# Layer kernel on 8 cores: the residual kept transposed on chip, the gates as columns, the weights re-laid, and the opening's loads in a new order

## What was changed

The host lays x with features on partitions and tokens along the row, and cuts each weight into 128 x 128 tiles, so that one column tile (all 8 chunks of k) is 4 KB of f32 in one piece on each partition. On the chip the residual keeps that layout: the down product has the weights stationary and gives features on partitions, so the gate is one number for each partition and goes into the add (`scalar_tensor_tensor`). A norm is now 8 squares on ACT, 7 adds on POOL, one matmul with ones, Ln and Exp on ACT, 8 multiplies on DVE and 8 modulations on ACT; no token is turned any more, by PE or DMA. Own tokens go in four groups of 480, the pieces are 4, 4, 3, 3, 4 and 4 column tiles, and the order of units at the seams of runs 0 and 1 is changed. The first loads are issued ahead of the branch that tells the two kinds of core apart, and the second group's tokens are loaded behind all gate and up tiles of the first piece.

```diff
-PIECES = [(0, 4), (4, 4), (8, 2), (10, 4), (14, 4), (18, 4)]
+WIDE = (PB, PB, PB, PB, X)
+PIECES = [(0, 4), (4, 4), (8, 3), (11, 3), (14, 4), (18, 4)]
...
+    def sequence(self, run):
+        tgs = tuple((self.first_tgs, self.own_tgs, range(self.tbs))[run])
+        plain = lambda qs: [(q, tg) for q in qs for tg in tgs]
+        a, b = NP - 2, NP - 1
+        end = [(a, tgs[0]), (a, tgs[1]), (b, tgs[0]), (b, tgs[1])] + [(q, tg) for tg in tgs[2:] for q in (a, b)]
+        if run == 0:
+            return plain(range(a)) + end
+        if run == 1:
+            return ([(q, tg) for tg in tgs[:-2] for q in (0, 1)] + [(q, tg) for q in (0, 1) for tg in tgs[-2:]]
+                    + plain(range(2, a)) + end)
+        return plain(range(NP))
+
...
+        us = G.norms[N].n / 2400.0
+
+        def steps():
+            for d in range(KC):
+                P.put("sq", N, d)
+                if d:
+                    P.put("acc", N, d)
+                if d % 2:
+                    yield 1.5
+            yield 5.0
+            P.put("ssum", N, us=us)
+            P.put("rms", N)
+            if table is not None:
+                P.put("table", table, N)
+            yield 3.0
+            for d in range(KC):
+                P.put("xn", N, d)
+                P.put("hmod", N, d)
+                if d % 2:
                     yield 1.0
...
     P.put("constants")
-    P.put("rows0")
-    for half in range(2):
+    for c4 in range(4):
         for j in range(2):
-            P.load("blk%d%d" % (j, half), "blk", j, half)
-    for half in range(2):
+            P.load("blk%d%d" % (j, c4), "blk", j, c4)
+    p0 = G.units[0]
+    for j in range(p0.nj):
         for nm in ("wg", "wu"):
-            P.load("%ss%d" % (nm, half), nm, 0, 0, half)
-        if not G.x:
-            P.load("x%d" % (1 + half), "xh", 1 + half)
-        elif half == 0:
-            P.load("x0", "xo", 0)
-    for i in range(4):
-        P.put("sumsq", ("h1", 0), i)
-    P.put("roots", ("h1", 0))
-    for i in range(4):
-        P.put("rowa" if i % 2 else "row", ("h1", 0), i)
-    for i in range(4):
-        P.put("tr0", i, us=8 * 0.056)
-    for half in range(2):
-        for c4 in (2 * half, 2 * half + 1):
-            for j in range(2):
-                mod(j, c4)
-        for c in range(4 * half, 4 * half + 4):
-            P.put("trmodv" if c % 2 else "trmoda", ("h1", 0), c)
+            P.load("%s%d%d" % (nm, p0.s, j), nm, 0, 0, j)
+    P.load("xh1", *(("xo", 0) if G.x else ("xh", 1)))
+    N0 = ("h1", 0)
+    for d in range(KC):
+        P.put("sq", N0, d)
+        if d:
+            P.put("acc", N0, d)
+    P.put("ssum", N0)
+    P.put("rms", N0)
+    P.put("table", "silu", N0)
+    for d in range(KC):
+        P.put("xn", N0, d)
+    for c4 in range(4):
+        for j in range(2):
+            mod(j, c4)
+        for c in (2 * c4, 2 * c4 + 1):
+            P.put("hmod", N0, c)
     if not G.x:
-        P.load("x3", "xh", 3)
+        P.load("xh2", "xh", 2)
+        P.load("xh3", "xh", 3)
+    run_all(load_d(0, 0, p0.s, p0.nj, False))
     P.load("blk2", "blk2", 2)
-    P.load("brow", "brow", 2)
-    run_all(load_d(0, 0, 1, 4, False))
-    n1 = {tg: P.spawn("n1", norm_pe(("h1", tg)), 6.5 if tg == 1 else 0.0) for tg in G.first_tgs[1:]}
+    P.t = 0.0
+    n1 = {tg: norm((0.0, 3.4, 17.0, 28.0)[tg], ("h1", tg)) for tg in G.first_tgs[1:]}
     h2, o1, o2, mods = {}, {}, {}, {}
 
     def gates():
         for c4 in range(4):
             mod(2, c4)
-        run_all(scale_task(0, 0, 4))
...
-                        t = mm(pss[bank][:], hid[u.hb][:, j, t4 * 128:(t4 + 1) * 128], WD[u.s][:, j, hf * 512:(hf + 1) * 512],
-                               j == 0, j == u.nj - 1)
+                        if d == 0 and u.first and u.loaded:
+                            pe.wait_ge(DS["wd%d%d" % (u.s, j)], at["wd", u.run, u.p, j])
+                        t = mm(pss[bank][:, 0:u.n], WD[u.s][:, j, d * 128:(d + 1) * 128], hid[u.hb][:, j, 0:u.n], j == 0, j == u.nj - 1)
...
+                if kind == "ssum":
+                    N, = key
+                    w = norms[N].n
+                    pe.wait_ge(S["acc"], at["acc", N, KC - 1])
+                    if n == 1:
+                        pe.wait_ge(S["memset"], 3)
+                    if small_before[(kind, *key)] is not None:
+                        sem, m = small_before[(kind, *key)]
+                        pe.wait_ge(S[sem], m)
+                    mm(pss[7][:, 0:w], ones_bf[:], accb[:, 0:w], True, True).then_inc(S["ssum"], 1)
...
+                elif kind == "rms":
+                    N, = key
+                    w = norms[N].n
+                    act.wait_ge(S["ssum"], n)
+                    if n > 1:
+                        act.wait_ge(S["xn"], at["xn", sum_before[N], KC - 1])
+                    act.activation(out=rinv[:, 0:w], in_=pss[7][:, 0:w], func=AF.Ln, scale=1.0 / D, bias=cols[:, 56:57]).then_inc(S["lnr"], 1)
+                    act.wait_ge(S["lnr"], n)
+                    act.activation(out=rinv[:, 0:w], in_=rinv[:, 0:w], func=AF.Exp, scale=-0.5).then_inc(S["rms"], 1)
+                elif kind == "table":
+                    act.activation(out=xch[:, 0:1], in_=cols[:, 56:57], func=AF.Silu if key[0] == "silu" else AF.Tanh)
...
+                elif kind == "hmod":
                     N, c = key
...
+                    act.activation(out=h[:, c, :], in_=h[:, c, :], func=AF.Identity, scale=cols[:, m.acol + c:m.acol + c + 1],
+                                   bias=cols[:, m.scol + c:m.scol + c + 1]).then_inc(S["hmod"], 1)
...
+                    tt(out=h_of(N)[:, d, :], in0=x_of(run, tg, d), in1=rinv[:, 0:norms[N].n], op=ALU.mult).then_inc(S["xn"], 1)
...
+                    stt(out=x, in0=pss[down_bank[n]][:, 0:u.n], scalar=gatec[:, li * KC + d:li * KC + d + 1], in1=x, op0=ALU.mult,
+                        op1=ALU.add).then_inc(S["xadd"], 1)
...
-                    tt(out=WD[u.s][:, j, :], in0=WD[u.s][:, j, :], in1=gtrows[:, 2 if run == 2 else 0, :], op=ALU.mult).then_inc(S["scale"], 1)
...
+                    o = u.s * 12288 + 4096 * ("wg", "wu", "wd").index(kind) + j * 1024
+                    pool.dma_start(out=Dw[:, o:o + 1024], in_=ffn_d[u.w][("wg", "wu", "wd").index(kind)][:, u.j0 + j, :]).then_inc(DS[n], 16)
...
+                elif kind == "acc":
+                    N, d = key
+                    w = norms[N].n
+                    pool.wait_ge(S["sq"], at["sq", N, d])
+                    if d > 1:
+                        pool.wait_ge(S["acc"], n - 1)
+                    if d == KC - 1 and sum_before[N]:
+                        pool.wait_ge(S["ssum"], at["ssum", sum_before[N]])
+                    pool.tensor_tensor(out=(accb if d == KC - 1 else accf)[:, 0:w], in0=(sqf[0] if d == 1 else accf)[:, 0:w],
+                                       in1=sqf[d % 2][:, 0:w], op=ALU.add).then_inc(S["acc"], 1)
...
+    def sync_opening(sp):
+        sp.dma_start(out=cact[:], in_=cT_d).then_inc(DS["c0"], 16)
+        for i in range(4):
+            sp.dma_start(out=A[:].bitcast(F32)[:, i * 2 * HB:(i + 1) * 2 * HB], in_=xh_d[:, 0, i * 2 * HB:(i + 1) * 2 * HB]).then_inc(DS["x0t%d" % i], 16)
+        for dst, src in ((gcols[:], gcol_d), (bcol[:], bcol_d), (qk[:, 0:2], qk_d), (cw[:], cw_d), (masks[:], masks_d)):
+            sp.dma_start(out=dst, in_=src).then_inc(DS["const"], 16)
+
+    def gpsimd_opening(pool):
+        for c4 in range(4):
+            for j in range(2):
+                o = c4 * 2048
+                dst = C[:, 8192 + o:10240 + o] if j else Dw[:, o:o + 2048]
+                c = j * KC + 2 * c4
+                pool.dma_start(out=dst, in_=wada_d[:, c:c + 2, :].rearrange("p c n -> p (c n)")).then_inc(DS["blk%d%d" % (j, c4)], 16)
+        for i, nm in enumerate(("wg", "wu")):
+            pool.dma_start(out=Dw[:, 12288 + i * 4096:13312 + i * 4096], in_=ffn_d[0][i][:, 0, :]).then_inc(DS["%s10" % nm], 16)
+
     with nc.Block() as block:
-        def either(behind, first):
+        def either(behind, first, opening=None):
             def body(e):
+                if opening is not None:
+                    opening(e)
                 core = e.partition_id()
                 with e.If(core % 4 == 0):
                     first(e)
...
+def _tiles(w):
+    return np.ascontiguousarray(w.reshape(KC, 128, -1, 128).transpose(1, 2, 0, 3).reshape(128, -1, KC * 128))
+
+
+def _chunks(w):
+    return np.ascontiguousarray(w.reshape(-1, 128, D).transpose(1, 0, 2))
```

More of the change, by code:

```diff
@@ L149, in __init__ @@
         self.loaded = not (run == 1 and q < 2)
[L150 to L153, removed]
+        self.n = geo.width(run, tg)
 MM = 512 / 2400.0
@@ L179, in order_of_work, with norm @@
     NH, HALOS, HALO_N = G.blocks, G.halos, G.halo_n
[L181 to L188, removed]
-                    yield 1.0
[L190 to L196, removed]
+    def norm(delay, N, mid=None, post=None, table="silu"):
+        us = G.norms[N].n / 2400.0
[16 more added lines that the diff above has]
```

(66 more changed lines are left out.)

933 lines of the change are left out of this document (350 added, 583 removed).

## What the kernel has to compute

```python
c_act = jax.nn.silu(c)
mod = c_act @ w_ada[l] + b_ada[l]                              # (B, 9D)
sh1, sc1, gt1, sh2, sc2, gt2, sh3, sc3, gt3 = jnp.split(mod, N_MOD, axis=-1)
h = modulate(rms_norm(x, norm_ffn1[l]), sh1, sc1)
x = x + 0.5 * gt1[:, None, :] * swiglu(h, ffn1_w_gate[l], ffn1_w_up[l], ffn1_w_down[l])
h = modulate(rms_norm(x, norm_mix[l]), sh2, sc2)
x = x + gt2[:, None, :] * hybrid_mixer(h, w_in[l], q_norm[l], k_norm[l], conv_w[l],
                                       w_attn_branch[l], w_conv_branch[l], w_out[l])
h = modulate(rms_norm(x, norm_ffn2[l]), sh3, sc3)
x = x + 0.5 * gt3[:, None, :] * swiglu(h, ffn2_w_gate[l], ffn2_w_up[l], ffn2_w_down[l])
```

## The kernel as it stood

| what | value |
| --- | --- |
| time, median of 3 runs | 2222.77 us (2219.64 to 2258.92) |
| span of the profiled execution (core 3) | 2220.1 us |
| spans of the 8 cores | 2180.2 to 2220.1 us |
| PE busy | 2133.0 us (96%) |
| DVE, ACT, POOL busy | 1025.1, 606.5, 496.5 us |
| PE busy from 0 to 50 us, from 50 to 100 us | 5.93 us, 34.47 us |
| PE busy from 100 to 200 us | 97.45 us |
| bytes landed per second, 0 to 50 us, 50 to 100 us | 139 GB/s, 223 GB/s |
| share of PE in the chain that ended last | 89% |

### Profiler output for the unedited kernel

How to read it: one execution, slowest core, us unless ns; L and a number is a source line. 1 busy time by engine, 2 the same in 40 slices (tenths; PEclk the granted TensorE clock), 3 DMA queues, 4 the chain that set the end, 5 groups by cost and what they waited for, 6 DMA issues and landing times.

```text
span 2220.1 us, 33838 instructions; the slowest of 8 cores (2180.2 to 2220.1 us)
## 1 busy us (share of the span) xinstructions
PE 2133.0 (96%) x11212; PEld 1027.6 (46%) x11212; DVE 1025.1 (46%) x1817; ACT 606.5 (27%) x1063; POOL 496.5 (22%) x607
## 2 busy tenths in 40 slices
PE   1799999999999999999999999999999999999999
PEld 1344444444444444444555555444444544444444
DVE  1154454345644444454455454656434454454444
ACT  2511111114211111135777777422212211111110
POOL 2111210105310122023656356410001221010100
PEclk8899999999999999999999999999999999999999
DMA  9843560308853566079424424861301454052402
GB/s 142 187 58 48 72 100 10 48 1 185 190 79 48 65 85 127 18 166 124 51 38 57 52 35 60 122 84 15 77 5 53 110 87 66 6 72 38 57 38 105
DMA packets 251680, 165.53 MB, mean 75 GB/s; under 512 B 168432, under 2 KB 232048, under 8 KB 249584
## 3 DMA queue, kind: packets, MB, share of 16 engines
q0 software_dynamic: 146832, 127.95, 36.2%
q1 hardware_dynamic: 104672, 35.31, 8.4%
HBM read 207.93 MB, written 19.92 MB: 103 GB/s over the span
## 4 chain that ended last, share of the span: by engine, by line
PE 89%; DMA 3%; issue 2%; POOL 1%; ACT 1%; SPq 1%; DVE 1%; another core or an unknown queue 0%; POOLq 0%; ACTq 0%; DVEq 0%
PE ps L1089 89%; DMA Dw<-ffn_w_gate 2%; SPq L2088 1%; ACT C L1444 1%; POOL C L2016 1%; DMA B<-Dw 0%; DMA C<-C 0%; POOL rstd L2011 0%; PE ps L1131 0%; DMA B<-C 0%; DVE B L1607 0%; DVE A L1618 0%; ACT Dw L1485 0%; DMA Dw<-ffn_w_up 0%
## 5 line engine op out<-in xcount | busy, mean ns | idle before, releaser
L1089 PE MATMUL ps<-B,Dw 128*128 128x512 bf16 (+3 forms) x6144 | 1314.1, 371 | 18.4 <-DMA Dw<-ffn_w_gate 7.6
L1089 PEld LDWEIGHTS ps<-B,Dw 128*128 128x128 bf16 x6144 | 595.6, 98 | 664.7 <-issue 38.5
L1466 ACT ACTIVATE E<-ps 128x512 f32<-128x512 f32 (+1 forms) x264 | 152.7, 578 | 1138.2 <-PE ps L1089 1131.4
L1613 DVE TENSOR_TENSOR E<-ps,E 128x512 bf16<-128x512 f32 (+1 forms) x256 | 171.1, 668 | 604.4 <-PE ps L1089 589.2
L1089 PE MATMUL ps<-Dw,E 128*128 128x512 bf16 x1960 | 442.1, 379 | 5.3 <-DVE A L1618 3.1
L1618 DVE TENSOR_TENSOR A<-ps,A 128x512 f32<-128x512 f32 x552 | 373.0, 690 | 79.1 <-PE ps L1089 77.6
L1089 PEld LDWEIGHTS ps<-Dw,E 128*128 128x128 bf16 x1960 | 188.0, 98 | 244.0 <-issue 27.1
L1924 POOL DMA_DIRECT2D Dw<-ffn_w_gate x60 | 42.5, 708 | 456.3 <-PE ps L1089 456.3
L1089 PE MATMUL ps<-B,C 128*128 128x512 bf16 (+1 forms) x512 | 114.1, 366 | 0.0
L1643 DVE CAST Dw<-ps 128x480 bf16<-128x480 f32 (+2 forms) x88 | 47.5, 554 | 118.7 <-PE ps L1089 118.7
L1963 POOL DMA_DIRECT2D Dw<-w_in x60 | 53.3, 897 | 161.4 <-PE ps L1089 155.6
(11 more groups left out here) (115 smaller groups left out, 1315.5 us busy)
## 6 DMA issues: line engine op xcount, KB each, us to landing
Dw<-w_in POOLq DMA_DIRECT2D x60, 256.0 KB, 6.4
Dw<-ffn_w_down POOLq DMA_DIRECT2D x58, 256.0 KB, 5.5
Dw<-ffn_w_gate POOLq DMA_DIRECT2D x48, 256.0 KB, 5.1
Dw<-ffn_w_up POOLq DMA_DIRECT2D x48, 256.0 KB, 5.0
C<-w_ada POOLq DMA_DIRECT2D x24, 512.0 KB, 7.2
out<-A SPq DMA_DIRECT2D x15, 512.0 KB, 2.7
A<-xh POOLq DMA_DIRECT2D x3, 2048.0 KB, 51.3
A<-xo POOLq DMA_DIRECT2D x3, 2048.0 KB, 10.4
```

The lines of the kernel that those rows point to most:

```text
L1089: return pe.matmul(out, lhsT=lhsT, rhs=rhs, start=first, stop=final)
L1466: act.activation(out=sgb[b][:, 0:w], in_=pss[b][:, 0:w], func=AF.Silu).then_inc(S["silu"], 1)
L1613: tt(out=hid[u.hb][:, j, 0:u.n], in0=pss[2 + j % 2][:, 0:u.n], in1=sgb[j % 2][:, 0:u.n], op=ALU.mult).then_inc(S["hid"], 1)
```

## On the chip

New time over old: 1.017, so slower.

The changed kernel took 2262.2 and 2262.5 us where the kernel before took 2219.6 and 2222.8; with the runs of the kernel before taken beside it the ratio is 1.017 (95% interval 1.009 to 1.025). Run once more later, unchanged, it took 2237.8 us, ratio 1.006 (1.004 to 1.008). (Runs in which a whole die ran slower are left out of the ratios.) It is slower both times, and the difference between the two has a cause of its own: in the first run cores 6 and 7 had a lower granted clock for a while, told of at the end. The other four long cores (all but cores 0 and 4, which hold less work) agree in both runs: 2232.1 to 2234.7 us, later 2231.8 to 2236.2. So the two kernels are compared here on core 3, the core of the earlier trace rows, which had no such stretch: 2220.1 us before, 2233.1 us after.

A forecast was written before the change was run, and what follows sets the result against it. PE, busy in 96% of the span, was taken to bound the kernel. Savings of 18 + 8 + 7 - 4 = 29 us, rounded up to 35, gave 2186 us, range 2156 to 2208 us.

The forecast's parts named there:

- The first gate product moves from 56.3 to 43 us: In the opening: 11 MB needed instead of 12, queue starting some 6 us sooner, first gate product near 43 us.
- Part of it is handed back, since PE waits for the second group's norm, some 15 us long; the opening saves 18 us: Second group's start: PE waits for a norm of squares, adds and multiplies, some 15 us; opening saves 18 us.
- Better order of the tiles gives back 10.4 us of waits for weights: In the opening: better order of weight tiles gives back 10.4 us of waits for gate and up weights.
- A better filled clock in the opening: In the opening: a better filled clock, for which the saving of 29 us was rounded up to 35.
- Transposes and gates save 8 us outside what is counted: PE transposes and the gates' row form (12.5 us, replaced by about 6): 12 us, of which 8 outside the opening.
- Waits at other seams go, 7 us: Waits for modulated groups (5.5 us), other seams and steadier queues without transposing DMAs: 7 us saved.
- 4 us for ACT's tables and for fuller DVE and POOL: ACT swapping tables at 20 norms and more DVE and POOL work, mostly hidden under PE: 4 us charged.
- The way to the other side that was named: Each of 20 norms holds gate and up products 4 us: 80 against 35, about 2268 us; over 2% slower: 0.04.

## Looking back

### Why the prediction was wrong

Forecast was 2186 us (range 2156 to 2208), 1.7% faster than the 2222.8 us before; measured was 0.6% to 1.7% slower. The main cause is the norm in its transposed form, at the three seams of the opening, where PE goes from one group of 512 tokens to the next. From the norm's first square to the group's first product it takes 17.9 to 19.4 us, and the 64 products that could hide it take 13.8. The old form needed 8.8 us to its first transposes and 13.9 to the first product, with PE idle for 2.5. With squares, adds, ones matmul, Ln and Exp of these three norms left out, and only the order and waits of their multiplies adapted, the kernel took 2203.1 us, ratio 0.990 to the kernel before, where the full changed kernel has 1.006 (2237.8 us). A second cause is the order of loads: with the second group's rows issued ahead of six of the eight first gate and up tiles the ratio was 1.002. How much of the chain's cost is its length, and how much the place of its steps in the engines' queues, stays open in part.

Step by step:

- *The first gate product moves from 56.3 to 43 us.* Nearly right: it came at 44.8 us, when its tile had landed at 42.8 (56.0 before). There was 1 MB of f32 less in front of it, and the queue starts at 1.6 us instead of 8.8. The forecast's own terms (11 of 12 MB in 47.5 us, a start 6 us sooner) give 46 us, not 43.
- *Part of it is handed back, since PE waits for the second group's norm, some 15 us long; the opening saves 18 us.* This step failed. The chain was sized too short: 15 us for squares, adds and multiplies, where 17.9, 19.4 and 18.3 were measured, because the ones matmul, Ln, Exp and two table loads were not in it; PE waits 5.2 us for these alone. And it was charged once, at some 5 us (13 + 10.4 - 18), but it stands at every seam. The first gate products of groups two, three and four each wait 5.2 us behind their ones matmul, and another 3.9 and 1.8 us go ahead of it in front of groups two and three. Then the first eight products of a group stand 0.70 us apart, at the pace of the modulations on ACT, 3.4 us over full speed, and half clock behind them costs 0.8 to 1.7 us more: 64 products take 18 to 19 us where 13.8 would do. The opening lost 14.2 us up to the first down product instead of saving 18.
- *Better order of the tiles gives back 10.4 us of waits for weights.* 3.5 of these 10.4 were counted twice, as they are the wait ahead of the first gate product, whose earlier start is the 13 us above. The other waits went, but 6.8 us came in their place: ACT stood at the squares of the second group until its rows had landed at 62.6 us, and the Silus that PE needed stood behind it. With the rows issued ahead of six of the tiles the kernel took 2229.1 us (ratio 1.002).
- *A better filled clock in the opening, for which the sum was rounded up by 6 us.* The sign was wrong: the mean granted clock was 0.75 between 60 and 160 us, where it had been 0.95. But the clock is not the root. With PE's pauses filled with idle products it was 0.90, and the kernel still took 2243.2 us (ratio 1.008), because the next group waits for the chain, not for PE, and its first products come at the pace of the modulations.
- *Transposes and gates save 8 us outside what is counted.* Right in part. All 96 PE transposes that were counted there stood ahead of 117 us, so nothing of their 12.7 us lay outside the opening, and the gate block of the opening took 4.4 us (142.2 to 146.5) where it took 4.75: the 64 narrow matmuls are short, and between each 16 PE waits 0.7 to 0.9 us for DVE to clear the one bank. Behind 160 us the gates did get cheaper, from 10.5 us of PE's busy time to 4.3; but 16 matmuls with ones came, 5.9 us. The terms named there do not add up to the 12 us that the 8 were taken from either: 6.6 and 6.1 for the transposes and 6.5 for the gates are 19.
- *Waits at other seams go, 7 us.* Missed. Behind 160 us PE waited 20.4 us before and 22.6 us after: the wait for modulated columns shrank from 5.5 to 4.6 us, that for DVE to take the down results grew from 3.1 to 7.2. At one of its longest (1.7 us, at 563.7 us) two multiplies of the next norm stood ahead in DVE's queue; at the other (1.9 us, at 607.1) a product that waited for a Silu.
- *4 us for ACT's tables and for fuller DVE and POOL.* No row shows this term by itself: from the first down product to the end the time is 1 us less than before, all gains and charges together, where the sum had 11 us saved.

The way to the other side that was named (every one of 20 norms holds PE up by 4 us, 2268 us) was near in its cause and not in its count: three norms do it, by 33 us in all up to the first down product, and the others hide mostly under products. That its 2268 us is close to the first 2262 us is chance, as 26 us of that time come from the lower clock of two cores, told of below.

### What to carry to other kernels

When a layout changes, redo the latency of every reduction, not only its busy time: a sum along the row came with the square for 0.19 us, across partitions it became seven serial adds, a matmul and a root over the whole tile. Busy shares do not show it (POOL was at 22% before and after); ask at each seam whether the chain is shorter than the work that hides it, and charge it as often as the seam occurs. Look also at the pace of its last step: eight modulations 0.70 us apart hold eight products back that need 0.216 us each. Before moving an early step of such a chain, look where its last step stands in the engines' in-order queues: moving the squares and adds alone left the ratio at 1.005, moving the root one column tile earlier as well gained 8.4 us (2229.4 against 2237.8).

### What the hardware showed

In the first profiled run of the changed kernel, the record of cores 6 and 7 shows neither of TensorE's two levels (0.5 and 1.0 of full speed) but 0.81, for 162 us on end. The windows of core 6 (columns: PE, PEld, DVE, ACT and POOL busy, granted clock, DMA share, GB/s):

```profile
160.00:320.00 160.00, 158.77 (x657) 67.30 (x669) 66.56 (x94) 12.54 (x21) 15.83 (x30) 0.81 0.43 63
320.00:340.00 20.00, 19.90 (x121) 9.50 (x121) 8.73 (x16) 2.39 (x4) 1.06 (x2) 1.00 0.05 8
```

PE had been busy at half and full clock in turns until then, and stayed busy. At 0.81 the 160 us held 657 products where core 6 had 812 in the later repeat (1.00 there), and cores 6 and 7 ended about 26 us behind core 5 of their die: that is the difference between 2262 and 2237 us. In the 2262.5 us run of that day the two cores were as late (2260.7 and 2260.9 us, core 5 at 2234.7); in the repeat and in the profiles of the five variants no core had such a stretch. What brings it, the chip or something in the opening, was not settled.

Half clock cost less here than its share of the time: between 60 and 160 us the mean clock rose from 0.75 to 0.90 with the pauses filled, and the end came no sooner (ratios 1.008 and 1.006, whose intervals overlap), because the chain of the norm ran on the other engines meanwhile. The clock did not stay up through the slow start of a group either: with products 0.70 us apart, ten of the third group's ran at half clock in spite of the 20 idle products just ahead of it.
